# A panel of merge gates ahead of the values, attention spread over it, and an outer product ahead of the first own fill

## The edit

The merge gate panel of branch 1, first half, becomes panel 3, between `ga` and the values `vb`; the panels of the other gates keep their place and are ordered branch 1, 0, 0. The tasks of attention are spread over its four fills. The y transpositions 4 to 7 now stand behind `zm` fills 7 to 10. The eight products of key sum and shift are made by GpSimd. The last but one outer product and the transposition of the own low-rank logits go ahead of the first own fill. The orders of VectorE and ScalarE follow.

```diff
-P_QA, P_KVQ, P_GA, P_VB, P_GB = range(5)
-P_ZM = (5, 6, 7, 8)
+P_QA, P_KVQ, P_GA, P_VB, P_GB = 0, 1, 2, 4, 5
+P_ZM = (3, 6, 7, 8)
+ZM_BRANCH, ZM_HALF = (1, 1, 0, 0), (0, 1, 0, 1)
...
-ORDER += [("ga", 0), ("ga", 1), ("vb", 0), ("vb", 1), ("s", 0), ("s", 1), ("gb", 0), ("gb", 1)]
-ORDER += [("zm", n) for n in range(16)]
+ORDER += [("ga", 0), ("ga", 1), *(("zm", n) for n in range(4))]
+ORDER += [("vb", 0), ("vb", 1), ("s", 0), ("s", 1), ("gb", 0), ("gb", 1)]
+ORDER += [("zm", n) for n in range(4, 16)]
...
# GpSimd
-            scan_lows = {("qb", 1): 0, ("ga", 0): 1, ("ga", 1): 2, ("vb", 0): 3}
+            scan_lows = {("qb", 1): 0, ("ga", 0): 1, ("ga", 1): 2, ("zm", 1): 3}
+            pool.wait_ge(ksum_row_ready, 1)
+            for k in range(KB):
+                last = nc.gpsimd.tensor_scalar(gt_plain[:, k, :], ksum_row[:], shift[:, k:k + 1], None, ALU.mult)
+            last.then_inc(gt_base_ready, 1)
+            pool.wait_ge(gt_base_ready, 1)
...
# TensorE
-            scan_step(PAIRS, lambda: own_fill("qa", 0), lambda: own_fill("qa", 1))
+            za_transpose(OWN)
+            outer(PREFIX - 2)
+            own_fill("qa", 0)
+            decay_logits(OWN)
+            outer(PREFIX - 1)
+            own_fill("qa", 1)
...
-                ("ga", 1): [lambda: scores(2), lambda: transpose_probs(1), lambda: attend(0), lambda: g_transpose(2)],
-                ("vb", 0): [lambda: scores(3), lambda: transpose_probs(2), lambda: attend(1), lambda: g_transpose(3)],
-                ("vb", 1): [lambda: transpose_probs(3), lambda: attend(2)],
-                ("s", 0): [lambda: attend(3)],
+                ("ga", 1): [lambda: scores(2), lambda: attend(0), lambda: g_transpose(2)],
+                ("zm", 0): [lambda: transpose_probs(1), lambda: g_transpose(3)],
+                ("zm", 1): [lambda: attend(1), lambda: scores(3)],
+                ("zm", 2): [lambda: transpose_probs(2)],
+                ("zm", 3): [lambda: attend(2)],
+                ("vb", 0): [lambda: transpose_probs(3)],
+                ("vb", 1): [lambda: attend(3)],
...
-                ("zm", 0): [lambda: y_transpose(3), lambda: key_values(1)],
-                ("zm", 1): [lambda: read_state(1)],
-                ("zm", 5): [lambda: y_transpose(4)],
...
+                ("zm", 4): [lambda: y_transpose(3), lambda: key_values(1)],
+                ("zm", 5): [lambda: read_state(1)],
+                ("zm", 7): [lambda: y_transpose(4)],
...
# VectorE
-            dve.wait_ge(ksum_row_ready, 1)
-            for k in range(KB):
-                last = V.tensor_scalar(gt_plain[:, k, :], ksum_row[:], shift[:, k:k + 1], None, ALU.mult)
-            link(last)
...
+                if t == 0:
+                    dve.wait_ge(gt_base_ready, 1)
...
             gate("ga", 0, 0, ya[:, 0, :])
+            bias_and_max(1)
             splits(("ga", 0))
-            bias_and_max(1)
             denominators(0)
             scan_result(1)
             gate("ga", 1, 1, ya[:, 1, :])
             splits(("ga", 1))
             bias_and_max(2)
-            denominators(1)
             scale_and_gate(0)
             scan_result(2)
+            splits(("zm", 0))
+            denominators(1)
+            scan_result(3)
+            splits(("zm", 1))
+            scale_and_gate(1)
+            bias_and_max(3)
+            splits(("zm", 2))
+            denominators(2)
+            splits(("zm", 3))
+            scale_and_gate(2)
             splits(("vb", 0))
-            bias_and_max(3)
-            denominators(2)
-            scale_and_gate(1)
-            scan_result(3)
+            denominators(3)
             splits(("vb", 1))
-            denominators(3)
-            scale_and_gate(2)
             first_state(0)
...
# ScalarE
-            probs_read(1)
             exponentials(2)
             scan_high(2)
+            merge_gate(0)
+            splits(("zm", 0))
+            probs_read(1)
+            scan_high(3)
+            merge_gate(1)
+            splits(("zm", 1))
+            exponentials(3)
+            merge_gate(2)
+            splits(("zm", 2))
+            probs_read(2)
+            merge_gate(3)
+            splits(("zm", 3))
             values(0)
             splits(("vb", 0))
-            probs_read(2)
-            exponentials(3)
-            scan_high(3)
+            probs_read(3)
             values(1)
             splits(("vb", 1))
-            probs_read(3)
```

More of the change, by code:

```diff
@@ L270, in build @@
         tanh_c c_two_ready c_full_row c_ready cols_squared cols_summed scale_summed shift_summed gate_summed gscale_ready shift_ready wkz_hi_ready wkz_ready kzrow_full kzrow_ready
-        masks_ready gate_full gate_row_ready
+        masks_ready gt_base_ready gate_full gate_row_ready
         xt_hi_ready xt_ready xr_squared seed_ready rs_ready rsrow_full rsrow_ready
@@ L284, in build @@
      tanh_c, c_two_ready, c_full_row, c_ready, cols_squared, cols_summed, scale_summed, shift_summed, gate_summed, gscale_ready, shift_ready, wkz_hi_ready, wkz_ready, kzrow_full, kzrow_ready,
-     masks_ready, gate_full, gate_row_ready,
+     masks_ready, gt_base_ready, gate_full, gate_row_ready,
      xt_hi_ready, xt_ready, xr_squared, seed_ready, rs_ready, rsrow_full, rsrow_ready,
@@ L919, in _ @@
                 ("gb", 1): [lambda: y_transpose(2), lambda: read_state(0)],
-                ("zm", 0): [lambda: y_transpose(3), lambda: key_values(1)],
-                ("zm", 1): [lambda: read_state(1)],
-                ("zm", 5): [lambda: y_transpose(4)],
-                ("zm", 6): [lambda: y_transpose(5)],
-                ("zm", 7): [lambda: y_transpose(6)],
-                ("zm", 8): [lambda: y_transpose(7)],
+                ("zm", 4): [lambda: y_transpose(3), lambda: key_values(1)],
+                ("zm", 5): [lambda: read_state(1)],
+                ("zm", 7): [lambda: y_transpose(4)],
+                ("zm", 8): [lambda: y_transpose(5)],
+                ("zm", 9): [lambda: y_transpose(6)],
+                ("zm", 10): [lambda: y_transpose(7)],
                 ("zm", 12): [gate_rows],
@@ L1407, in _ @@
             gate_output(0)
-            splits(("zm", 0))
+            splits(("zm", 4))
             y_low(3)
             update_state(1)
-            splits(("zm", 1))
+            splits(("zm", 5))
             gate_output(1)
             normalise_output()
-            for n in range(2, 16):
+            for n in range(6, 16):
                 splits(("zm", n))
-                if 5 <= n < 9:
-                    y_low(n - 1)
+                if 7 <= n < 11:
+                    y_low(n - 3)
             for n in range(KB):
@@ L1677, in merge_gate @@
                 panel, b = n // 4, n % 4
-                dst = (gate_a, gate_b)[panel % 2]
-                A(dst[:, 4 * (panel // 2) + b, :], full(("zm", n))[:, :NT], ACT.Tanh, scale=0.5).then_inc(frees(("zm", n)), 1)
+                dst = (gate_a, gate_b)[ZM_BRANCH[panel]]
+                A(dst[:, 4 * ZM_HALF[panel] + b, :], full(("zm", n))[:, :NT], ACT.Tanh, scale=0.5).then_inc(frees(("zm", n)), 1)
             queries(2)
@@ L1724, in _ @@
             output_squares(0)
-            merge_gate(0)
-            splits(("zm", 0))
+            merge_gate(4)
+            splits(("zm", 4))
             y_high(3)
-            merge_gate(1)
-            splits(("zm", 1))
+            merge_gate(5)
+            splits(("zm", 5))
             output_squares(1)
-            for n in range(2, 16):
+            for n in range(6, 16):
                 merge_gate(n)
@@ L1738, in _ @@
                 splits(("zm", n))
-                if 5 <= n < 9:
-                    y_high(n - 1)
+                if 7 <= n < 11:
+                    y_high(n - 3)
             for n in range(KB):
@@ L1804 @@
     kvq = np.concatenate([w_in[:, KA:GA], w_in[:, QB:KBC]], axis=1)
-    zm = [w_in[:, ZM + b * D + half * 512:ZM + b * D + half * 512 + 512] for half in range(2) for b in range(2)]
+    zm = [w_in[:, ZM + b * D + half * 512:ZM + b * D + half * 512 + 512] for b, half in zip(ZM_BRANCH, ZM_HALF)]
     br = np.concatenate([w_branch_a, w_branch_b], axis=0)
-    panels = [qa, kvq, w_in[:, GA:QB], w_in[:, VB:GB], w_in[:, GB:ZA], *zm, br[:, :512], br[:, 512:], w_out[:, :512], w_out[:, 512:]]
+    panels = [qa, kvq, w_in[:, GA:QB], zm[0], w_in[:, VB:GB], w_in[:, GB:ZA], *zm[1:], br[:, :512], br[:, 512:], w_out[:, :512], w_out[:, 512:]]
     w_panels = np.stack(panels).reshape(PANELS, 4, 2, P, 512).transpose(0, 1, 3, 2, 4).reshape(QUARTERS, P, 2, 512)
```

## What the kernel has to compute

```python
h = rms_norm(x, g_norm) * (1 + scale) + shift          # scale, shift, gate from silu(c) @ ada_w + ada_b
qa, ka, va, ga, qb, kb, vb, gb, za, zm = split_columns(h @ w_in)

# branch A: query chunk c (64 tokens) reads key chunks c-1 and c; 8 heads, 2 key heads, sinks, ALiBi
scores = einsum(qc, kwin) / 8 - slopes * dist
probs = softmax(concat([scores, sink]))[..., :-1]
ya = einsum(probs, vwin) * silu(ga)

# branch B: gated linear attention, state read at the end of the chunk; 4 heads, key 64, value 128
log_alpha = log_sigmoid(za @ w_alpha + b_alpha) / 16
S_c = exp(total_c) * S_{c-1} + (k_dec_c)^T v_c
ob = q @ S_chunk
yb = rms_norm(ob, g_head) * silu(gb)

merge = sigmoid(zm)                                    # two gates of 1024 channels
merged = merge[0] * (ya @ w_br_a) + merge[1] * (yb @ w_br_b)
out = rms_norm(x + gate * (merged @ w_out), final_norm_g)
```

## Baseline

| | |
|---|---|
| median of 3 runs | 356.45 us (354.55 to 357.66) |
| profiled execution, slowest core | span 355.6 us (cores 348.6 to 355.6) |
| TensorE busy | 312.4 us (88%) |
| VectorE busy | 220.9 us (62%) |
| ScalarE busy | 168.5 us (47%) |
| GpSimd busy | 27.4 us (8%) |
| mean granted clock of that core | 0.966 |

### One profiled run, no edit

How to read it: one execution, slowest core, us unless ns; L and a number is a source line. 1 busy time by engine, 2 the same in 40 slices (tenths; PEclk the granted TensorE clock), 3 DMA queues, 4 the chain that set the end, 5 groups by cost and what they waited for, 6 DMA issues and landing times.

```text
span 355.6 us, 5221 instructions; the slowest of 8 cores (348.6 to 355.6 us)
## 1 busy us (share of the span) xinstructions
PE 312.4 (88%) x2022; PEld 264.5 (74%) x2022; DVE 220.9 (62%) x463; ACT 168.5 (47%) x313; POOL 27.4 (8%) x29
## 2 busy tenths in 40 slices
PE   4029997898989999959999989989999999899991
PEld 3029997865746667637799867877899999899791
DVE  1787585647377888862647475666685344655845
ACT  2336225777156672443552765614546435533512
POOL 0000000000000000000000111100000000377121
PEclk9997899699999999989999998999999999999998
DMA  7999919987666497000054270045443676474103
GB/s 178 311 325 334 321 18 273 316 285 276 252 220 231 125 330 321 0 0 2 12 227 133 107 236 0 2 149 167 159 142 109 224 230 249 173 234 165 76 0 118
DMA packets 17276, 62.48 MB, mean 176 GB/s; under 512 B 1970, under 2 KB 2148, under 8 KB 16996
## 3 DMA queue, kind: packets, MB, share of 16 engines
q1 hardware_dynamic: 16692, 60.58, 50.8%
q10 hardware_dynamic: 560, 1.57, 1.6%
HBM read 61.10 MB, written 1.05 MB: 175 GB/s over the span
## 4 chain that ended last, share of the span: by engine, by line
PE 59%; DVE 17%; ACT 9%; DMA 8%; issue 3%; POOL 2%; SPq 1%; DVEq 0%; ACTq 0%; POOLq 0%
PE bank L538 15%; PE bank L540 14%; PE bank L539 14%; PE bank L646 7%; DMA xt_raw<-in_x_cols 5%; DVE w_lo L1141 4%; DMA xr_raw<-in_x_rows 2%; PE bank L575 1%; ACT xt_hi L1470 1%; ACT w_hi L1501 1%; DVE xt_lo L1008 1%; DMA w_raw<-in_w_panels 1%; ACT squares L1477 1%; DVE gate_tiles L964 1%; POOL m_lo L517 1%
## 5 line engine op out<-in xcount | busy, mean ns | idle before, releaser
L1141 DVE TENSOR_TENSOR w_lo<-w_raw,w_hi 128x1024 fp32r<-128x1024 f32 x52 | 62.4, 1231 | 38.0 <-ACT w_hi L1501 37.9
L538 PE MATMUL bank<-h_hi,w_hi 128*128 128x256 f32 (+1 forms) x192 | 57.0, 297 | 4.3 <-DVE w_lo L1141 4.3
L539 PE MATMUL bank<-h_lo,w_hi 128*128 128x256 f32 (+1 forms) x192 | 55.3, 288 | 0.0
L540 PE MATMUL bank<-h_hi,w_lo 128*128 128x256 f32 (+1 forms) x192 | 55.2, 288 | 0.0
L1501 ACT ACTIVATE w_hi<-w_raw 128x1024 fp32r<-128x1024 f32 x52 | 53.0, 1051 | 4.6 <-DMA w_raw<-in_w_panels 4.6
L538 PE MATMUL bank<-wkz_hi,xt_hi 128*128 128x272 f32 x96 | 31.9, 332 | 18.6 <-DVE xt_lo L1008 18.2
L538 PEld LDWEIGHTS bank<-h_hi,w_hi 128*128 128x128 f32 x192 | 37.3, 194 | 5.6 <-issue 5.1
L539 PEld LDWEIGHTS bank<-h_lo,w_hi 128*128 128x128 f32 x192 | 37.4, 195 | 0.3 <-issue 0.2
L540 PEld LDWEIGHTS bank<-h_hi,w_lo 128*128 128x128 f32 x192 | 37.3, 194 | 0.0
L538 PEld LDWEIGHTS bank<-wkz_hi,xt_hi 128*128 128x128 f32 x96 | 21.0, 219 | 20.3 <-DVE xt_lo L1008 16.2
L540 PE MATMUL bank<-wkz_hi,xt_lo 128*128 128x272 f32 x96 | 30.5, 318 | 0.0
(11 more groups left out here) (246 smaller groups left out, 675.6 us busy)
## 6 DMA issues: line engine op xcount, KB each, us to landing
w_raw<-in_w_panels SPq DMA_DIRECT2D x52, 512.0 KB, 5.8
xt_raw<-in_x_cols SPq DMA_DIRECT2D x12, 512.0 KB, 12.0
xr_raw<-in_x_rows SPq DMA_DIRECT2D x12, 512.0 KB, 6.3
gate_tiles<-in_ada_t SPq DMA_DIRECT2D x8, 512.0 KB, 6.9
ada_shift<-in_ada_t SPq DMA_DIRECT2D x3, 1024.0 KB, 12.8
ada_scale<-in_ada_t SPq DMA_DIRECT2D x2, 1024.0 KB, 13.9
xt_raw_more<-in_x_cols SPq DMA_DIRECT2D x4, 512.0 KB, 7.3
h_raw<-in_x_own SPq DMA_DIRECT2D x1, 1280.0 KB, 7.8
```

Of the source, the lines that this page charges most:

```text
L538: mm(o, a_hi, b_hi, start=start, stop=False)
L539: mm(o, a_hi, b_lo, start=False, stop=False)
L540: return mm(o, a_lo, b_hi, start=False, stop=stop)
L1141: V.tensor_tensor(w_lo[:, r], w_raw[:, r], w_hi[:, r].bitcast(F32), ALU.subtract).then_inc(w_ready, 1)
```

## Measured

The edit cost 0.87% of the run time.

| | median | range | ratio to the kernel before |
|---|---|---|---|
| before | 356.72 us | 354.55 to 357.66 (9 runs) | 1 |
| changed | 359.75 us | 358.40 to 361.56 (9 runs) | 1.0087 (95% interval 1.0059 to 1.0115) |

The kernel became slower by 0.9% or 3.1 us (0.0087 x 356.72), where 350.2 us had been forecast. The profiled execution of the changed kernel has a span of 357.5 us on its slowest core.

What follows compares the result with a forecast made beforehand. TensorE was taken to bound the rearranged stretch, about 154 to 270 us. Terms -3.3 - 2.9 - 1.2 + 1.2 = -6.2 us took 356.45 us to 350.2 us, range 346.8 to 353.4.

Steps and rivals of the forecast that it cites:

- The list of new waits: TensorE after the change: one new wait only, the fifth transposition of y waiting for the normalised output, +1.2 us.
- the waits of 1.7 and 1.2 us in attention: TensorE's waits for unit 1's exponentials and a unit's scaling: both go, -1.7 us and -1.2 us.
- the slow stretch behind the first: 2.8 us at clock 0.50 behind the wait for unit 1's exponentials: most of it goes, -1.2 us.
- The early outer product: TensorE's 4.0 us stop for first split weights: start about 2.5 us earlier, 0.8 us of clock saved, -3.3 us.
- The strongest way to the other side: Moved panel: VectorE and ScalarE fall behind, bank and split waits reach 8 us, end 358 us; slower by over 1%: 0.07.
- Moving the products frees VectorE: no term: Eight shift products moved to GpSimd: frees VectorE, which isn't last there, so no term in the sum.
- The wait for the normalised output: Fifth transposition of y, two fills behind the last state read instead of four: a new wait, +1.2 us.

## Afterwards

### Why the prediction was wrong

The main cause of the slower time is one place in ScalarE's order. Attention goes in four units, 0 to 3. The change puts the copy of unit 2's transposed probabilities behind the exponentials of unit 3, a gate and a weight split. The copy's input was ready at 221 us, the exponentials' only at 224.7 us, and TensorE waited 4.4 us for the copy and then ran 3.5 us at a granted clock of 0.51, 1.7 us more (3.4 us more on four of the eight cores). With the exponentials alone moved behind that copy, gate and split, the kernel took 353.3 us instead of 359.8 us, against 357.1 us for the kernel before: the loss of 0.9% became a gain of 1.2%.

- **The list of new waits is the step that failed.** The forecast counted one new wait, 1.2 us for the normalised output of branch B, and struck out the waits of 1.7 and 1.2 us in attention, with the slow stretch behind the first, because TensorE's order puts fills between them and what they waited for. These two did go. But it did not follow ScalarE's and VectorE's own orders through the four new fills. There the changed kernel has 1.8 us for low weights, then either 1.3 us for the copy of unit 1's probabilities (two cores) or 1.7 us of lost clock (six), and 4.4 us for the copy of unit 2's with the half clock behind it. With the outer product put back and everything else of the change kept, the kernel took 363.3 us, 6.6 us above the kernel before by the ratio, where the forecast's terms give -2.9 - 1.2 + 1.2 = -2.9 us for that part.
- **The early outer product: right in kind, its clock term too small.** Forecast was 3.3 us: a start 2.5 us earlier and half of 1.6 us of lost clock. Moved alone, it gave 5.5 us (351.6 against 357.1 us; 3.5 to 7.0 us by the interval). The stop fell from 4.0 to 1.5 us. The 1.6 us of lost clock behind it were read from the slowest core; six of the eight cores lost 3.4 us there (6.8 us at 0.51 on core 0), the mean is 3.0 us, and with the product moved 0.2 us is left of it. The slowest core also shows a second stretch, behind the 1.7 us wait, at 0.50 before and at 1.00 here. That is luck of the core: two cores lost clock there before, and five with the product moved.
- **The strongest way to the other side** was that ScalarE and VectorE, with attention and four more bank reads in one order, fall behind, that the waits for banks and splits add up to 8 us, and that the kernel ends at 358 us. It was given a small chance and came near: TensorE did wait for these two engines' orders, but for no bank; of 7.5 us of new waits in the moved panel on the slowest core 1.8 us were for a split and 5.7 us for copies of probabilities, and the kernel ended later, at 359.75 us.
- **"Moving the products frees VectorE: no term" was wrong.** GpSimd took 7.24 us for what VectorE did in 2.19 us, VectorE then stood still for 3.25 us, and the table load ahead of the gate's tanh came 1.05 us later relative to TensorE. With the products back on VectorE the changed kernel took 358.2 us, 1.6 us less. An operation of 128x256 with a per-partition scalar took 905 ns on GpSimd against 274 ns on VectorE (7.24 / 8 and 2.19 / 8). The Trainium skill, "GPSIMD Engine Reference", section "When to use GPSIMD", has elementwise work with two inputs about twice as slow there and says "1-input is roughly line-rate". These operations, 3.3 times as long with one tensor input, don't bear that out, and the measurement decides.
- **The wait for the normalised output** was forecast at 1.2 us and measured at 1.1 us.

Would the moved panel have gained with a better order? No run shows a gain. With the exponentials moved in ScalarE's order, and with the products on VectorE as well, the ratios to the kernel before are 0.9885 and 0.9874; with the outer product alone it is 0.9853. The intervals are 0.4 to 0.7% to either side and overlap, so that a small gain is neither shown nor excluded. The waits of 1.7 and 1.2 us that the panel removes are paid back by 1.8 us for low weights (0.8 us with the products on VectorE), 1.3 us for a copy of probabilities or 1.7 us of clock, and 1.1 us for y.

ScalarE was idle for 4.2 us with the copy's input ready and the next instruction in its order not. The Trainium skill, "PSUM — Partial Sum Buffer", section "Engine vs sequencer instructions", says that the queues of ScalarE, VectorE and GpSimd are strictly first in, first out; the trace agrees with its 4.2 us.

### What to carry to other kernels

When work is spread so that TensorE no longer waits, write down for each evacuation when its input is ready and what stands ahead of it in its engine's order: an item whose input comes late (exponentials behind a maximum) goes behind every copy, gate and split that is ready sooner. Time each part of a compound change alone; here one part of six lines on one engine gave 5.2 us and the rest lost 6.6. Read the clock from every core before pricing it: the slowest core of the kernel before showed half of what six others lost. An engine with spare time is no gain if the moved work is 3.3 times as long there and its result is waited for within that time.

### What the runs showed that was not expected

- A wait of 1.7 us had no fixed price in clock here. In the kernel before, two of the eight cores lost clock behind it, the slowest among them (2.8 us at 0.50), and six stayed at 1.00 from 200 to 217 us. With only the outer product moved, five cores lost clock behind the same wait, and three did not, two of them among the slowest (349.0 and 349.1 us). The 1.5 us wait for the decayed keys cost no clock on any core of the changed kernel (1.00 from 140 to 166 us), but did on one core of the kernel with only the outer product moved (0.50 from 150 to 153 us). Behind the 4.4 us wait of the changed kernel, the slowest core ran at 0.51 for 3.5 us, and core 0 at 0.53 for 6.8 us.
- Lost clock can stand in for a wait. In the changed kernel, and in it with the exponentials moved or with the outer product put back, every core whose clock fell behind the 1.8 us wait (six, six and four of eight) reached the second `attend` late enough to find its copy there; every other core waited 1.3 us for it. With the products back on VectorE no core lost clock there and all eight waited. A list of waits of one core doesn't show such a trade.
- Moving four transpositions of y two fills later on TensorE slowed the queue of weights, which had nothing to do with them but a place in order: 5.1 us on the issuing queue became 3.35 us on TensorE. The move removed a wait of 1.1 us and made the kernel 1.4% slower.
- GpSimd's multiplication of 128x256 values by a column took 905 ns, its two-input subtraction of 128x512 took 1.27 to 1.30 us: per value the operation with one input was the slower one, 0.028 against 0.019 to 0.020 ns.
